# Order of ScalarE and VectorE around the RMS norms: first-half squares ahead of weight highs, second tokens' square and diagonal ahead of the first tokens' eviction

**Profiler page.** One profiled execution on the slowest core, in us unless ns is written; L12 is line 12 of the kernel. 1 busy time (PEld: TensorE's weight loads), 2 busy tenths in 40 slices (PEclk: granted clock), 3 DMA queues, 4 the chain that ended last, 5 costly groups with the idle time before them and its releaser, 6 DMA issues.

```text
span 2259.5 us, 30417 instructions
## 1 busy us (share of the span) xinstructions
PE 2097.5 (93%) x12502; PEld 1410.3 (62%) x12502; DVE 1028.2 (46%) x1605; ACT 689.1 (30%) x887; POOL 0.6 (0%) x6
## 2 busy tenths in 40 slices
PE   7999998999999999999999998699799989998998
PEld 7999986853333333333333333486599879888996
DVE  5998856342222222222222222564355546465554
ACT  4434554411111111111111111363443344544333
POOL 0000000000000000000000000000000000000000
PEclk9999998989999999999999999799899999999999
DMA  9555567589999999999999999467735545353552
GB/s 316 178 193 185 199 222 279 208 334 412 429 428 429 429 428 429 429 428 429 428 428 429 428 428 398 182 221 260 250 124 187 177 159 187 130 187 121 179 186 84
DMA packets 181929, 652.77 MB, mean 289 GB/s; under 512 B 6704, under 2 KB 70192, under 8 KB 156880
## 3 DMA queue, kind: packets, MB, share of 16 engines
q1 hardware_dynamic: 181840, 651.47, 73.6%
HBM read 650.40 MB, written 1.05 MB: 288 GB/s over the span
## 4 chain that ended last, share of the span: by engine, by line
PE 63%; DMA 31%; DVE 3%; ACT 2%; issue 1%; SPq 0%; DVEq 0%; ACTq 0%
PE bank L741 30%; DMA ring<-w_down 29%; PE bank L762 13%; PE pair L1004 6%; PE bank L977 4%; PE bank L776 1%; PE bank L809 1%; PE pair L809 1%; PE bank L732 1%; PE pair L958 1%; ACT w_high L1329 1%; DVE ring_low L1861 0%; DMA ring<-w_xv 0%; DMA ring<-att_w_o 0%; PE bank L817 0%
## 5 line engine op out<-in xcount | busy, mean ns | idle before, releaser
L1861 DVE TENSOR_TENSOR ring_low<-ring,w_high 128x2048 fp32r<-128x2048 f32 x180 | 407.4, 2267 | 279.4 <-ACT w_high L1329 277.9
L741 PE MATMUL bank<-x_high,w_high 128*128 128x256 f32 x1760 | 502.4, 285 | 17.0 <-DVE ring_low L1861 16.8
L741 PE MATMUL bank<-x_high,ring_low 128*128 128x256 f32 x1760 | 499.0, 284 | 0.0
L741 PE MATMUL bank<-x_low,w_high 128*128 128x256 f32 x1760 | 499.0, 284 | 0.0
L977 PE MATMUL bank<-ring,arena 128*64 128x512 f32 x2048 | 459.1, 597 | 17.7 <-DMA ring<-w_gu 17.1
L1329 ACT ACTIVATE w_high<-ring 128x2048 fp32r<-128x2048 f32 x180 | 340.0, 1892 | 287.4 <-PE bank L762 119.5
L741 PEld LDWEIGHTS bank<-x_high,w_high 128*128 128x128 f32 x1760 | 338.7, 192 | 21.6 <-issue 21.0
L977 PEld LDWEIGHTS bank<-ring,arena 128*64 128x64 f32 x2048 | 142.4, 137 | 324.3 <-issue 268.4
L2271 DVE TENSOR_TENSOR arena<-bank,par 128x512 f32<-128x512 f32 x64 | 44.0, 687 | 649.5 <-PE bank L987 649.5
L741 PEld LDWEIGHTS bank<-x_low,w_high 128*128 128x128 f32 x1760 | 338.7, 192 | 1.0 <-issue 1.0
L741 PEld LDWEIGHTS bank<-x_high,ring_low 128*128 128x128 f32 x1760 | 338.6, 192 | 0.0
(11 more groups left out here) (306 smaller groups left out, 1885.6 us busy)
## 6 DMA issues: line engine op xcount, KB each, us to landing
ring<-w_gu SPq DMA_DIRECT2D x128, 2048.0 KB, 24.9
ring<-w_down SPq DMA_DIRECT2D x64, 2048.0 KB, 25.4
ring<-ada_w SPq DMA_DIRECT2D x24, 2048.0 KB, 9.2
ring<-ffn_w_gate_up SPq DMA_DIRECT2D x44, 1024.0 KB, 7.6
ring<-ret_w_in SPq DMA_DIRECT2D x12, 2048.0 KB, 7.9
ring<-w_in SPq DMA_DIRECT2D x10, 2048.0 KB, 7.8
ring<-w_in SPq DMA_DIRECT2D x16, 1024.0 KB, 10.2
ring<-ffn_w_down SPq DMA_DIRECT2D x8, 2048.0 KB, 7.7
```

The source lines that it names most:

```text
L741: mm = pe.matmul(acc_bank[:, ch * T:(ch + 1) * T], w[:, k, ch * P:(ch + 1) * P], xs[:, kk, :], start=kk + ch + n == 0, stop=kk == b.kc - 1 ...
L1861: V.tensor_tensor(low_part(u), raw_part(u), high_part(u).bitcast(F32), ALU.subtract).then_inc(sem("w_low"), 1)
```

**Old kernel.**

- time, median of 3 executions: 2261.11 us (2258.53 to 2263.92)
- the profiled execution: 2261.26 us, span 2259.5 us
- granted TensorE clock, mean: 0.977
- TensorE matmul busy: 2097.5 us (93%)
- VectorE busy: 1028.2 us (46%)
- ScalarE busy: 689.1 us (30%)
- HBM: 288 GB/s over the span

**Task.**

```python
def rms_norm(x, g):
    xf = x.astype(jnp.float32)
    y = xf * lax.rsqrt(jnp.mean(xf * xf, axis=-1, keepdims=True) + NORM_EPS)
    return (y * g.astype(jnp.float32)).astype(x.dtype)
...
    for layer in range(DEPTH_2):
        shift_m, scale_m, gate_m, shift_f, scale_f, gate_f = ada_mod(c, ada_w[layer], ada_b[layer])
        h = modulate(rms_norm(x, norm_gains[layer, 0]), shift_m, scale_m)
        ...
        x = x + gate_m * y
        h = modulate(rms_norm(x, norm_gains[layer, 1]), shift_f, scale_f)
        x = x + gate_f * swiglu(h, ffn_w_gate_up[layer], ffn_w_down[layer])
    return rms_norm(x, final_norm)
```

**Change tried.** In every norm that follows a gated add, ScalarE's squares of the first feature half move from behind the weight highs of the next stage to a place in the middle of the product (`first_squares`), together with the load of the root's table. ScalarE then computes squares and roots of both token groups before it evicts the first group's turned banks, where it did one group after the other. VectorE scales the second group's diagonal ahead of its own eviction of the first group. The first norm (`h0`) gets the same order on both engines; it has no `first_squares`.

```diff
--- before.py
+++ after.py
@@ -1406,8 +1406,16 @@
                     else:
                         sum_squares(i, 1)
                     rms_root(i, whole)
+                for i in range(TT):
                     turn_out(t, i)
                     split_high(name, t.block, (2 * i, 2 * i + 1))
+
+            def first_squares(blocks):
+
+                high_until(ahead(blocks[0].groups[1]))
+                ready_roots()
+                for i in range(TT):
+                    sum_squares(i, 0)
 
             def gate_row_in(n):
 
@@ -1644,9 +1652,6 @@
                 root(i, 0)
             turn_rms(t_h[0], "h0", True)
             def feed_forward(layer):
-                ready_roots()
-                for i in range(TT):
-                    sum_squares(i, 0)
                 turn_rms(t_h[2 * layer + 1], ("h1", "h3")[layer])
                 for i, b in enumerate(gate_up[layer]):
                     m = layer * (FC // 2) + i
@@ -1766,12 +1771,11 @@
             ada_take(22)
             ada_take(23)
             gate_row_in(0)
+            first_squares(ao)
             high_until(units_of(gate_up[0][0])[1])
             feed_forward(0)
+            first_squares(down[0])
             high_until(units_of(rq[0])[1])
-            ready_roots()
-            for i in range(TT):
-                sum_squares(i, 0)
             turn_rms(t_h[2], "h2")
             copy_features(rq, q2)
             copy_features(rk, kk2)
@@ -1826,17 +1830,16 @@
                 for j in range(2):
                     ret_silu(h, j)
                 ret_high(h)
-            high_until(units_of(ro[1])[1])
+            high_until(units_of(ro[0])[-1])
             gate_row_in(2)
+            first_squares(ro)
             high_until(units_of(gate_up[1][0])[1])
             feed_forward(1)
+            first_squares(down[1])
             high_until(len(plan.units) - 1)
-            ready_roots()
-            for o in range(2):
-                for i in range(TT):
-                    sum_squares(i, o)
-                    if o:
-                        rms_root(i)
+            for i in range(TT):
+                sum_squares(i, 1)
+                rms_root(i)
 
 
         @block.vector
@@ -2476,10 +2480,9 @@
             def turn_scaled(t, name):
 
                 def then(i):
+                    scale_diag(t, i)
                     if i:
                         turn_out(t, 0)
-                    scale_diag(t, i)
-                    if i:
                         split_low(name, (0,))
                         turn_out(t, 1)
                         split_low(name, (1, 2, 3))
```

**After the run.** The kernel needs nearly the same time, 0.49% less.

The changed kernel takes 2250.70 us (median of 6 runs, 2247.71 to 2253.39) against 2261.97 us for the kernel before (6 runs): 11.3 us less, ratio 0.9951 with a 95% interval of 0.994 to 0.9962. The profiled execution spans 2249.2 us against 2259.5 us.

A forecast was written before the change was run, and what follows sets the result against it. TensorE's waits for the norm's serial chain through VectorE and ScalarE were taken to decide. Gains of 4 + 3 + 5 + 3 = 15 us, perhaps 1 us from the clock, took 2261.1 to 2245 us, 80% between 2240 and 2252.

The forecast's parts named there:

- The norm's serial chain sets the gaps: Where the change acts, TensorE waits for square, root, reciprocal and scaled diagonal on VectorE and ScalarE; long products stay untouched.
- First norm, 4 us: In the first norm both diagonals come before the evictions, so the second turn follows the first directly: 4.0 us saved.
- Attention output, 3 us: Behind the attention output, earlier squares start the second turn near 1636 instead of 1640.17; next product about 3 us earlier.
- First feed-forward, 5 us: After the first feed-forward the last unit is shorter and the second turn waited and ran slow: 5 us saved.
- Behind the last feed-forward, nothing: Behind the last feed-forward the first squares were already off the path, so no gain.
- ends alike: 3 us more: The retention output ends like the attention output, so another 3 us is saved there.
- The strongest way to the other side: First squares wait for VectorE's adds mid-product, holding back weight highs; TensorE dry 4 us in each of four products: about 2261.
- 1 us from the clock: Perhaps 1 us saved because shorter gaps leave fewer slow matmuls on TensorE.

**Why the prediction was right in direction and missed a step.**

**The main cause.** The kernel got 11.3 us faster (2261.97 to 2250.70 us, ratio 0.9951, 0.994 to 0.9962) because the second token group's square, root and diagonal no longer stand behind the first group's evictions and splits. TensorE's wait for the diagonals fell from 21.4 to 4.5 us. With this order alone the kernel took 2246.60 us against 2262.08, less than with the whole change; with the moved first-half squares alone, 2255.86 us. Summed over the stretches of the trace around the four norms (called stages here), the order is worth 13.2 us and the moved squares 6.1 us. Against them stands a loss of 6 to 9 us that the same change brought in at the retention output.

**The norm's serial chain sets the gaps, and the busy engines don't matter: right.** TensorE's busy time stayed (2097.5 to 2095.6 us); the difference lies in its waits and in the clock.

**First norm, 4 us: right, a little small.** The second turn used to start 4.0 us after the first had ended; it now follows it, and the next product starts 4.16 us sooner. The stage became 4.96 us shorter, as that product's first pass also ran faster (3.11 us instead of 3.91).

**Attention output, 3 us: right.** The second turn was to start about 4 us sooner, and ScalarE's first eviction and splits to keep some of that back. TensorE starts the second turn 3.3 us and the next product 2.5 us sooner, counted from the start of the attention output's product. That product itself ran 0.8 us slow (the same 84 matmuls took 19.90 us here and 19.10 us in the changed kernel with only its weight highs put back ahead of the gate row); without this it would be 4.1 and 3.3 us. The stage up to the end of that product's first pass is 4.54 us shorter, since the first pass of 24 matmuls took 3.11 us instead of 5.14. That part was luck: with identical code up to there, the kernel with the highs put back took 4.61 us for it.

**First feed-forward, 5 us: somewhat large.** The next product does start 4.9 us sooner, but its first pass then ran slow: 24 matmuls took 4.50 us, where they took 3.43 us before, and 3.1 us at a granted clock of 1.00. The stage gained 3.85 us. The slow matmuls were not removed, they moved from the second turn (3.61 to 2.05 us) to the product.

**Behind the last feed-forward, nothing: right.** From that stage's long product to the end of the kernel it took 194.2 us before and 194.1 us after.

**Retention output, "ends alike: 3 us more": wrong, and this is the step that failed.** The stage became 3.1 us longer (40.56 to 43.69 us). The prediction read the moved squares and overlooked that the same edit shortened what ScalarE does ahead of the gate row. ScalarE makes the highs (rounded copies of the weights, without which TensorE can't go on); ahead of the gate row it used to make them two units into the second half of the output, and now stops at the end of the first. The gate row (the gate's values, spread over the tokens by a small product on TensorE) comes between the two halves, so ScalarE waited 15.21 us for it while buffers for highs came free, and TensorE then waited 4.86 us for weights: first for the high, then for the low that VectorE makes from it. Behind that gap the granted clock was 0.50, the lower of the two levels (1.2 of 2.4 GHz), for 6 us, in which TensorE did 14 matmuls instead of 28. The Trainium skill ("TensorE: Matmul & The Clock Gate", "What's actually happening") has the array's clock fall to half after idleness and be released by activity; this case's trace agrees, with 0.50 behind the gap and 1.00 after it. The Trainium skill ("PSUM — Partial Sum Buffer", "Engine vs sequencer instructions") calls ScalarE's queue strict first in, first out; the 15.21 us in which highs that could have been made stood behind a waiting copy agree with that. With the highs put back ahead of the gate row, and the rest of the change kept, the stage took 34.28 us and the kernel 2244.69 us; with only this line changed in the kernel before, the kernel rose from 2262.08 to 2269.97 us. So the line costs 6.0 and 7.9 us by the medians of these two pairs, and 9.4 and 7.0 us by their stages. In both, gap and slow product behind it make up 7.9 to 8.0 us; the rest is the varying speed of the passes behind.

**The strongest way to the other side, moved squares that starve TensorE for 4 us in each of four products: TensorE did run dry, but at one place and for another reason.** ScalarE was held back in one product only, by the gate row and not by the squares. The prediction ruled starving out by two units of weights already prepared; at the retention output the change itself had taken these two units out of the list ahead of the gate row. In the kernel with the highs restored the squares stand in the middle of all four products, and TensorE has no wait of the kind: there the two units prepared ahead carry it, as the prediction argued.

**The sum.** The forecast was 15 us and 1 us from the clock, so 2245 us. The three stages that held gave 13.4 us in place of 12 and the retention output cost 3.1 us in place of giving 3: 10.2 us by stages. The retention output alone accounts for 6.1 us between forecast and result, and the forecast's range held the result near its upper end because it was wide enough for that, not because this term was foreseen. The kernel with the highs put back came to 2244.69 us, close to 2245, but again by terms that offset each other (retention output 6.3 us instead of 3, first feed-forward 3.8 instead of 5). The clock was undersized and taken as a bonus only: in single stages slow or fast matmuls moved the time by 1 to 3 us in either direction (2.0 us gained in the pass behind the attention output, 1.1 us lost behind the first feed-forward, 3.1 us lost behind the gap).

**What to carry to other kernels.**

When work is moved ahead of a wait in an engine's list, look at every other instruction whose place against that wait changes too: preparing work that has free buffers belongs ahead of the wait, as far as its buffers reach, or another engine runs dry. When two groups go through the same serial chain over two engines, do the short steps that release the other engine for both groups first, and the evictions after them: here that alone took 15.5 us off the kernel, and taking the early squares off the path alone 6.2 us. A stage that "ends alike" has to be read in its own diff lines and in its own rows.

**What was not expected of the hardware.**

A gap of 4.86 us cost TensorE some 3 us more behind it, at a granted clock of 0.50. Behind the three norms that follow a product, the first pass of 24 matmuls took 3.11, 4.50 and 4.60 us in the changed kernel, and 4.61, 4.60 and 3.10 us in the kernel with the weight highs put back ahead of the gate row, with the same order of work and the same wait of 2.3 us ahead of each pass. Behind the attention output the two kernels do not even differ yet. What decides which pass is slow was not settled; an estimate of a small change in such a gap is uncertain by 1 to 2 us for this alone.
